# Two projections from un-normalised activations behind three norms of a two-layer decoder trunk, and a reordered start

## The diff under test

Behind norms 1, 2 and 4 the first two units no longer read normed tiles. They multiply the weights with x times the modulation's scale, split into high and low parts (`raw_high`, `raw_low`), while the root is still being made; VectorE multiplies the unit's output in PSUM with the root of each column (`rooted`), and ScalarE adds the weights' product with the shift (`shifted`). That product and the sample columns, whose scale and shift differ by request, come from 24 matmuls of 66 columns for each unit (`samples_and_shift`). The sums of squares and the spreading of the root are placed among these units' matmuls. The third and fourth unit go first through tiles 0 to 3 one after the other, and then share tiles 4 to 7 (`tile_shared_pair`). At the start `cT` alone is loaded ahead of x on SyncE's queue, the ten other tables on ScalarE's queue, and the tables of the recurrence's lambda are computed behind the first chunk of modulations.

```diff
+RAW_HI = {1: (0, 1, 2, 3, 4, 10, 11, 12), 2: tuple(range(KT)), 4: tuple(range(KT, 2 * KT))}
+RAW_LO = {1: (8, 9, 5, 6, 7, 13, 14, 15), 2: tuple(range(KT, 2 * KT)), 4: tuple(range(KT))}
+RAW_ORDER = (1, 2, 4)
+ROOT_ORDER = (3, 0, 1, 2)
+def raw_needed(n, k):
+    return max(r for r in range(KT) for t in (RAW_HI[n][r], RAW_LO[n][r]) if t in (k, KT + k)) + 1
...
-        for dst, src in ((CT, "cT"), (MODB, "mod_b"), (NGAIN, "gains"), (ID, "ident"), (CQ, "mask"),
-                         (RGP, "rg_par"), (H0, "rg_h0"), (KVB, "kv_b"), (EA, "pick_head"), (BM, "req_rows"), (MQ, "pick_q")):
-            sp.dma_start(dst[:], I[src]).then_inc(S["consts"], 16)
+        sp.dma_start(CT[:], I["cT"]).then_inc(S["c_in"], 16)
...
+        def tile_shared_pair(fresh, apart=KT // 2):
+            for k, u in [(k, u) for u in range(2) for k in range(apart)] + [(k, u) for k in range(apart, KT) for u in range(2)]:
+                if k == 0:
+                    pe.wait_ge(split.sem, split.next())
+                    pe.wait_ge(free[u].sem, free[u].next())
+                if u == 0:
+                    pe.wait_ge(fresh.sem, fresh.next())
+                mm = job(u, lambda n: WH[:, u, k * P:(k + 1) * P], lambda n: WL[:, u, k * P:(k + 1) * P], HH, HL, (k,),
+                         first=k == 0, last=k == KT - 1)
+                if k == KT - 1:
+                    mm.then_inc(ready[u], 1)
+        def raw_units(n):
+            def part(u, k, w_, x, tiles_of, first, last):
+                for c, (lo, hi) in enumerate(RAW_PIECES):
+                    o = SLOT[u] + 512 * c
+                    mm = pe.matmul(PS[:, o:o + hi - lo], w_[:, u, k * P:(k + 1) * P], HN[:, tiles_of[n][k], lo:hi],
+                                   start=first, stop=last)
+                return mm
+            def high(u, k):
+                part(u, k, WH, HN, RAW_HI, k == 0, False)
+                part(u, k, WL, HN, RAW_HI, False, False)
+            def low(u, k):
+                return part(u, k, WH, HN, RAW_LO, False, k == KT - 1)
+            def samples_and_shift(u):
+                o = SLOT[u] + 1024 + SEQ - 2 * PC
+                for k in range(KT):
+                    for w_, x in ((WH, HH), (WL, HH), (WH, HL)):
+                        mm = pe.matmul(PS[:, o:o + T - SEQ], w_[:, u, k * P:(k + 1) * P], x[:, k, SEQ:T], start=False,
+                                       stop=k == KT - 1 and x is HL, skip_group_check=True)
+                mm.then_inc(S["raw_shift"], 1)
+            def square_sums():
+                pe.wait_ge(acc.sem, acc.next(KT - 2))
+                acc.next(2)
+                for j in range(4):
+                    pe.matmul(PS[32 * j:32 * j + 32, 3072:3072 + QUARTER], ONES[:, 0:32],
+                              ACC[:, quarter(j):quarter(j) + QUARTER], start=True, stop=True, skip_group_check=True)
+                for u in range(2):
+                    pe.wait_ge(sq.sem, sq.next(1 if u else KT - 1))
+                    for j in range(4):
+                        mm = pe.matmul(PS[32 * j:32 * j + 32, 3072:3072 + QUARTER], ONES[:, 0:32],
+                                       SQ[:, u, quarter(j):quarter(j) + QUARTER], start=False, stop=True,
+                                       skip_group_check=True)
+                mm.then_inc(S["sums_done"], 1)
+            def spread_two(half):
+                if half:
+                    pe.wait_ge(kept.sem, kept.next(2))
+                    kept.next(2)
+                else:
+                    pe.wait_ge(rows_done.sem, rows_done.next())
+                for i in range(2):
+                    j, o = ROOT_ORDER[2 * half + i], 3072 + 512 * i
+                    pe.matmul(PS[:, o:o + QUARTER], ONES[32 * j:32 * j + 1, :], SV[32 * j:32 * j + 1, 2, :],
+                              start=True, stop=True).then_inc(S["rs_psum"], 1)
+            hh.next(KT)
+            his.next()
+            for u in range(2):
+                pe.wait_ge(split.sem, split.next())
+            pe.wait_ge(free[0].sem, free[0].next())
+            for k in range(KT):
+                pe.wait_ge(raw_hi.sem, raw_hi.next())
+                high(0, k)
+                if k == 3:
+                    square_sums()
+            pe.wait_ge(free[1].sem, free[1].next())
+            for k in range(KT // 2):
+                high(1, k)
+                if k % 2:
+                    spread_two(k // 2)
+            for k in range(KT):
+                pe.wait_ge(raw_lo.sem, raw_lo.next())
+                mm = low(0, k)
+            mm.then_inc(S["raw_main"], 1)
+            for k in range(KT // 2):
+                low(1, k).then_inc(S["raw_used"], 1)
+            for k in range(KT // 2, KT):
+                if k == KT // 2 + 1:
+                    pe.wait_ge(samples_in.sem, samples_in.next())
+                    pe.wait_ge(S["raw_scaled"], 2 * RAW_ORDER.index(n) + 1)
+                    samples_and_shift(0)
+                high(1, k)
+                mm = low(1, k)
+                if k < KT - 1:
+                    mm.then_inc(S["raw_used"], 1)
+            mm.then_inc(S["raw_main"], 1)
+            samples_and_shift(1)
...
-                unit_job(0, xh, xl, fresh)
-                unit_job(1, xh, xl)
+                tile_shared_pair(fresh)
                 pairs -= 1
...
-            two_units()
-            up(GC - 1)
+            raw_units(n)
+            up(GC - 1, hn)
             with rounds(pe, NG - 1, {split: 12, free[0]: 8, free[1]: 8, act_chunk: GC}):
...
-        ffn()
-        norm()
-        two_units()
+        ffn(1)
+        raw_units(2)
+        tile_shared_pair(hn)
         pe.wait_ge(S["lf_w"], 16)
         pe.wait_ge(free[0].sem, free[0].next())
         for k in range(KT):
...
+        def raw_high(n, k, tile):
+            act.activation(HN[:, tile, 0:SEQ], X[:, k, 0:SEQ], ACT.Copy, scale=MOD[:, NORMS[n][1] + k, 0:1])\
+               .then_inc(S["raw_hi"], 1)
+        def shifted(u):
+            act.wait_ge(raw_shift.sem, raw_shift.next())
+            act.sem_inc(S["used_act"], 1)
+            act.wait_ge(raw_scaled.sem, raw_scaled.next())
+            o = SLOT[u] + 1024 + TC - 2 * PC
+            chain(act.activation(SHC[:], PS[:, o:o + 2], ACT.Copy))
+            act.activation(two_banks(u), two_banks(u), ACT.Identity, bias=SHC[:, 0:1])
+            act.activation(third_prompt(u), third_prompt(u), ACT.Identity, bias=SHC[:, 0:1]).then_inc(ready[u].sem, 1)
+        def raw_norm(n, beside):
+            roots(own_ready=False)
+            for i, j in enumerate(ROOT_ORDER):
+                act.wait_ge(spread.sem, spread.next())
+                a, b = QUARTER * j, min(QUARTER * j + QUARTER, T)
+                o = 3072 + 512 * (i % 2) + a - quarter(j)
+                act.activation(RS[:, a:b], PS[:, o:o + b - a], ACT.Copy).then_inc(S["act_root"], 1)
...
+            for k in range(KT):
+                act.wait_ge(S["raw_used"], (KT - 1) * RAW_ORDER.index(n) + min(raw_needed(n, k), KT - 1))
+                if raw_needed(n, k) == KT:
+                    act.wait_ge(S["raw_main"], 2 * RAW_ORDER.index(n) + 2)
+                act.wait_ge(tn.sem, tn.next())
+                act.activation(HH[:, k, 0:SEQ], (TQ if n == 2 else TN)[:, k % 2, 0:SEQ], ACT.Identity,
+                               bias=MOD[:, sh + k, 0:1]).then_inc(S["act_hi"], 1)
+                if k in beside:
+                    beside[k]()
+        for dst, src in ((ID, "ident"), (MODB, "mod_b"), (NGAIN, "gains"), (RGP, "rg_par"), (CQ, "mask"),
+                         (H0, "rg_h0"), (KVB, "kv_b"), (EA, "pick_head"), (BM, "req_rows"), (MQ, "pick_q")):
+            act.dma_start(dst[:], I[src]).then_inc(S["consts"], 16)
+        act.wait_ge(S["c_in"], 16)
+        act.activation(SG[:], CT[:], ACT.Sigmoid).then_inc(S["sigmoid"], 1)
         act.wait_ge(S["filled"], 3)
-        act.activation(SG[:], CT[:], ACT.Sigmoid).then_inc(S["sigmoid"], 1)
+        act.wait_ge(S["x_in"], 16)
+        squares()
+        act.wait_ge(S["consts"], 16 * (N_CONSTS - 1))
         chain(act.activation(SPT[:, 0, :], RGP[:, :, 7], ACT.Abs))
         act.activation(SPT[:, 1, :], SPT[:, 0, :], ACT.Exp, scale=-1.0).then_inc(S["lam_exp"], 1)
-        act.wait_ge(S["x_in"], 16)
-        squares()
...
+            raw_norm(n, {0: lambda: shifted(0), 1: lambda: first_up(0), 2: lambda: tap_out(0, 0),
+                         3: lambda: shifted(1), 4: lambda: first_up(1), 5: lambda: tap_out(0, 1)})
...
+        raw_norm(2, {0: lambda: first_key(0), 1: lambda: key_staged(0, 0), 2: lambda: halves_out(0, KSC, 0),
+                     3: lambda: first_key(1), 4: lambda: key_staged(1, 0), 6: lambda: halves_out(1, KSC, 0)})
...
+        def raw_low(n, k, high, low):
+            dve.wait_ge(raw_hi.sem, raw_hi.next())
+            STT(HN[:, low, 0:SEQ], X[:, k, 0:SEQ], MOD[:, NORMS[n][1] + k, 0:1], HN[:, high, 0:SEQ].bitcast(F32),
+                ALU.mult, ALU.subtract).then_inc(S["raw_lo"], 1)
+        def rooted(n, u):
```

(134 more changed lines are left out.)

98 lines of the change are left out of this document (64 added, 34 removed).

## The computation

```python
def _modnorm(x, g, shift, scale):
    n = _rmsnorm(x, g) * (1.0 + scale.astype(jnp.float32)[:, None, :]) + shift.astype(jnp.float32)[:, None, :]
    return n.astype(x.dtype)
...
for l in range(DEPTH):                    # DEPTH = 2
    mod = c_act @ p['mod_w'][l] + p['mod_b'][l]
    sh1, sc1, g1, sh2, sc2, g2 = jnp.split(mod, 6, axis=-1)
    hn = _modnorm(x, p['norm_mix_g'][l], sh1, sc1)
    ...                                   # recurrent block (l = 0) or attention (l = 1) gives out
    x = x + ((1.0 + g1)[:, None, :] * out).astype(x.dtype)
    hn = _modnorm(x, p['norm_ffn_g'][l], sh2, sc2)
    out, fb = _conv_ffn(hn, ffn_buf[l], p['ffn_w_up'][l], p['ffn_conv_w'][l], p['ffn_conv_b'][l], p['ffn_w_down'][l])
    x = x + ((1.0 + g2)[:, None, :] * out).astype(x.dtype)
    if l == N_A_LAYERS - 1:
        hk = _modnorm(x, p['kv_norm_g'], kv_shift, kv_scale)
        proj = hk @ p['kv_w']             # keys, values, forget logits
y = _rmsnorm(x, p['final_norm_g'])
```

## Baseline

| | before |
|---|---|
| time, median of 3 runs | 3135.05 us (3131.7 to 3136.63) |
| time of the profiled execution | 3128.05 us |
| its span | 3126.6 us |
| TensorE busy (PE) | 2976.7 us, 95% |
| VectorE busy (DVE) | 1389.6 us, 44% |
| ScalarE busy (ACT) | 870.7 us, 28% |
| GpSimd busy (POOL) | 1134.3 us, 36% |
| mean granted TensorE clock | 0.977 |

### Its profile

The page is one execution under the profiler, slowest core; times in us unless marked ns, Lnnn a source line. Parts: engine busy times, 40 slices in busy tenths (PEclk is TensorE's granted clock), DMA queues, the critical chain, the costliest instruction groups (busy, mean ns, idle before and its releaser), DMA issues.

```text
span 3126.6 us, 49177 instructions
## 1 busy us (share of the span) xinstructions
PE 2976.7 (95%) x19358; PEld 2782.6 (89%) x19358; DVE 1389.6 (44%) x2015; ACT 870.7 (28%) x1464; POOL 1134.3 (36%) x567
## 2 busy tenths in 40 slices
PE   6999999899999999998999899989899999999996
PEld 4877789899999999997999766648899999999996
DVE  6455761643443444345103365642543434344345
ACT  3233440431221212123212255541340312122122
POOL 1322246333333333332333355534333333333331
PEclk8999999999999999999999899999999999999998
DMA  6776122111111111111534555583111111111111
GB/s 223 249 249 239 52 101 74 47 41 47 40 47 40 47 40 47 41 41 66 164 136 171 145 124 118 163 347 115 47 40 48 40 47 40 47 40 47 40 47 70
DMA packets 100218, 294.62 MB, mean 94 GB/s; under 512 B 15008, under 2 KB 16416, under 8 KB 99856
## 3 DMA queue, kind: packets, MB, share of 16 engines
q1 hardware_dynamic: 86368, 243.53, 23.6%
q10 hardware_dynamic: 13744, 49.61, 4.6%
HBM read 253.00 MB, written 40.10 MB: 94 GB/s over the span
## 4 chain that ended last, share of the span: by engine, by line
PE 45%; issue 28%; POOL 9%; DVE 2%; ACT 1%; DMA 1%; SPq 0%; POOLq 0%; ACTq 0%; DVEq 0%
PE PS L689 36%; POOL WH L625 5%; POOL WL L628 4%; PE PS L1002 2%; PE PS L985 2%; PE PS L969 1%; PE PS L970 1%; PE PS L707 1%; ACT PX L1430 1%; DMA KB<-in_cache_k 0%; PE PS L1016 0%; PE PS L1048 0%; DVE X L2059 0%; DMA Q<-logs 0%; PE PS L971 0%
## 5 line engine op out<-in xcount | busy, mean ns | idle before, releaser
L625 POOL TENSOR_TENSOR WH<-WRAW,ZERO 128x1024 fp32r<-128x1024 f32 x212 | 416.7, 1966 | 1751.8 <-ACTq L1135 1240.7
L689 PE MATMUL PS<-HH,WH 128*128 128x342 f32 (+1 forms) x3120 | 691.8, 330 | 11.4 <-ACT RI L1226 3.8
L689 PE MATMUL PS<-HH,WL 128*128 128x342 f32 (+1 forms) x3120 | 690.3, 329 | 0.0
L689 PE MATMUL PS<-HL,WH 128*128 128x342 f32 (+1 forms) x3120 | 690.0, 330 | 0.0
L689 PEld LDWEIGHTS PS<-HH,WH 128*128 128x128 f32 x3120 | 553.8, 189 | 20.6 <-issue 17.2
L628 POOL TENSOR_TENSOR WL<-WRAW,WH 128x1024 fp32r<-128x1024 f32 x212 | 550.4, 2596 | 16.6
L689 PEld LDWEIGHTS PS<-HL,WH 128*128 128x128 f32 x3120 | 555.3, 190 | 0.0
L689 PEld LDWEIGHTS PS<-HH,WL 128*128 128x128 f32 x3120 | 552.1, 189 | 0.0
L1828 DVE SCALAR_TENSOR_TENSOR FC<-FU,FCW,FC 128x1024 f32<-128x1024 f32 x96 | 240.2, 2502 | 569.8 <-ACT FC L1282 569.8
L689 PE MATMUL PS<-AH,WH 128*128 128x342 f32 (+1 forms) x1152 | 255.0, 329 | 6.9 <-DVE AL L1846 5.0
L1277 ACT ACTIVATE FU<-PS 128x1026 f32<-128x1026 f32 x96 | 98.8, 1029 | 562.9 <-PE PS L689 561.6
(11 more groups left out here) (264 smaller groups left out, 3518.3 us busy)
## 6 DMA issues: line engine op xcount, KB each, us to landing
WRAW<-in_wstream SPq DMA_DIRECT2D x212, 512.0 KB, 3.5
MS<-in_mod_w SPq DMA_DIRECT2D x96, 512.0 KB, 7.0
KB<-in_cache_k SPq DMA_DIRECT2D x32, 512.0 KB, 8.9
VB<-in_cache_v SPq DMA_DIRECT2D x32, 512.0 KB, 7.7
K<-k_split SPq DMA_DIRECT2D x48, 256.0 KB
Q<-q_split SPq DMA_DIRECT2D x48, 256.0 KB
out_kv<-STG ACTq DMA_DIRECT2D x16, 545.0 KB, 3.1
MU<-in_mod_w SPq DMA_DIRECT2D x16, 512.0 KB, 13.3
```

Of the source, the lines that this page charges most:

```text
L625: pool.tensor_tensor(WH[:, u, :], WRAW[:, u, :], ZERO[:].broadcast_to([P, UNIT]), ALU.add).then_inc(hi.sem, 1)
L689: mm = pe.matmul(PS[:, o:o + hi - lo], lhs(n), rhs[:, k, lo:hi], start=first and n == 0 and m == 0, stop=last and n == len(kts) - 1 and m ...
```

## Expected

TensorE was taken to bound the kernel, stalling at each norm on the root and first normed tiles. Winning 9 us at the norms and 3 us at the start made 12 us: 3123 us, range 3108 to 3135.

## On the chip

New time over old: 1.0103, so slower.

The kernel became slower: 3164.32 us (3162.6 to 3168.37) against 3133.38 us (3130.92 to 3136.63), medians of four runs each, a ratio of 1.0103 with a 95% interval of 1.0091 to 1.0116. The forecast of 3123 us had the wrong sign. The profiled execution after spans 3161.2 us, before 3126.6 us: 34.6 us more.

A forecast was written before the change was run, and what follows sets the result against it.

The forecast's parts named there:

- the change fills this time with raw matmuls: At each norm, raw matmuls occupy the 13.6 us TensorE loses there, about 40 us over three norms.
- the waits behind the raw pair: After the raw units, slots come free only after VectorE's root and ScalarE's shift and evacuation: 3 to 5 us a norm.
- a wait for a slot: Third and fourth unit end almost together, so their successor waits for a slot; counted within 3 to 5 us a norm.
- the forecast's other side: Slot waits behind the raw pair reach 10 us a norm, TensorE restarts at lower clock: about 3144 us; slower, chance 0.09.
- The price of the raw pair: Per norm: small matmuls 2.5 us a unit, 3.6 us a pair after shorter banks; root spreading 1.3, sums about as much.
- The gain: At the norms, of 13.6 us some 10 to 11 come back as costs; 3 us a norm, 9 in all, are won.
- The start: At kernel start, the stream begins about 4.5 us earlier, moved lambda tables take back some 1.5: 3 us won.

## Afterwards

### Why the prediction was wrong

The forecast was 3123 us, 12 us faster; the kernel takes 3164.32 us, 31 us slower, 29 us above the top of the range.

**The main cause is a wait that the sum did not have.** The raw units, the first two units on un-normalised activations, were meant to start at once behind the projection. They wait for the split weights of both units before the first matmul. GpSimd can split the second unit's weights only when the projection's last unit has released that buffer, and the two steps take 1.89 + 2.35 us at norm 4. So TensorE stood 4.6 us at norms 1 and 4 and 6.9 us at norm 2, just where it was to be kept busy, and went on at a granted clock of 0.50 for at least 3 us. With this wait alone moved to the second unit, the kernel took 3144.2 us: 20 of the 31 us. The wait could have been foreseen from the diff (two splits are waited for at the head of the raw code) and from the trace of before, where the same split starts at 2218.86 us, as the projection ends, and lasts until 2223.2.

**The step that failed** is "the change fills this time with raw matmuls": it let them follow the projection with no wait, and put the wait at their head at nothing without a reason. It measured 16.1 us at the three norms. A second term was too small: the forecast put the waits behind the raw pair at 3 to 5 us a norm, from one duration, ScalarE's evacuation, and with no list of what the next matmul waits for. They measured 7.1, 10.6 and 7.6 us at norms 1, 2 and 4, 25.3 us instead of 9 to 15. These are:

- The third and fourth unit share the last four tiles and end together. The forecast named this, but expected a wait for a slot and gave it no price of its own; at norms 1 and 4 it is a wait of 3.1 us for their successor's split weights. Ending the two units apart took 7.2 us off the changed kernel; sharing the tiles, put alone into the kernel before, cost it 7.8 us.
- At the fourth normed tile TensorE waits for VectorE's low half, 3.0 us at norms 1 and 4 and 1.3 us at norm 2. That operation takes 1.28 us alone and up to 3.4 us beside GpSimd's splits, which now fall among the normed tiles; in the kernel before, at norm 4, they started behind the last of them. No run isolated what this costs.
- At norms 1 and 4 the fourth unit waits 1.0 and 1.6 us for the second slot, at norm 2 the keys' low halves hold TensorE for 6.6 us there and for 2.7 us ahead of the forget logits.

**The lower clock** was only in the forecast's other side ("waits reach 10 us a norm and TensorE restarts at a lower clock, 3144 us", at 9%). That was the right mechanism behind the raw pair, where the waits came near it; it left out the split, and with it 20 us. The same matmuls are busy 188.6 us in the three norm stages (from one projection's end to the third pair of units behind it) with the waits. In a repaired kernel, with the split waited for late, the last tiles taken unit by unit, and the sums of squares and the keys' work moved, they are busy 179.9 us: 8.7 us went to slow stretches (the mean granted clock of the stages is 0.90 to 0.95 against 0.97 to 0.98).

**The price of the raw pair was right.** Forecast were 3.6 us a norm above the 24.5 us of a normal pair, and 2.6 us for the sums and the spreading. In the repaired kernel the pair at norm 4 takes 31.4 us to the next pair's first matmul (2217.87 to 2249.23). Of these 2.8 us are sums and spreading, and 28.5 us the pair, 4.0 above 24.5. TensorE's busy time in the three stages rose by 10.2 us, less than three times that; the kernel before ran 34 us of its stages at a granted clock of 0.50, the repaired kernel 10 us. The 24 small matmuls take 2.6 us (from 577.97 to 580.57 us at norm 1), forecast 2.5.

**The gain was too high even without these waits.** Of the 13.6 us that the two units behind a projection took above their 24.5 us of matmuls, the forecast won 3 us a norm. The repaired kernel took 3127.6 us, 0.14% under before. Its three norm stages took 198.7 us against 198.0: 9.5 us less idle, 10.2 us more work. At norm 4 its raw pair was done 6.8 us sooner than the normed pair of before (31.4 against 38.2 us), but the next pair then took 32.1 us instead of 24.1: waits of 3.2 us for a tile, 1.1 for a slot and 1.9 for weights, 6.2 us where 3 to 5 were forecast, and a slow restart. With raw units kept at norm 2 alone the kernel took 3128.6 us, so no gain from them is seen at the other two norms. The limit behind the raw pair is the chain of VectorE and ScalarE (root, shift, tiles, evacuation): leaving out 13.9 us of small matmuls saved at most 4.2 us, because TensorE then waited 5.15 us at norm 1 for a slot that ScalarE had yet to empty.

**The start** gained nearly what was forecast where the stream begins, 2.4 to 2.6 us at the first projection against 3. What of it reaches the end is open: the new start in the kernel before gave 3132.07 us against 3132.79, with an interval from 4.1 us faster to 1.9 us slower. The forecast took an early lead for a lead at the end without a reason.

Put together: waits 26 to 32 us above the forecast (16.1 at the head, 10 to 16 behind the pair), 8.7 us of slow stretches and up to some 2 us of the start make 35 to 43 us, of the 43 us between the forecast change of −12 and the measured +31.

What stays open: where the repaired kernel's 3 to 5 us come from, since its norm stages show none of them. The new start, which it shares, may be the source, but no run tells.

### What to carry to other kernels

Put the wait for a buffer in front of its first reader, not at the head of the block: here, with two buffers, the second one's refill began only when the block before had ended. Work moved into a gap must be priced by what it asks of all engines and by the order in which it gives buffers and slots back; let two units end apart, so that their successors' weights can be prepared in turn. Where a gap is set by a chain on other engines, extra TensorE work there must be less than the waiting it replaces: here, with the avoidable waits repaired, 10.2 us of work replaced 9.5 us of waiting.

### What was not expected of the hardware

GpSimd's splits slow VectorE beside them. Timelines of VectorE and GpSimd in the changed kernel at norm 4:

```profile
2284.02 3.38 DVE L1811 SCALAR_TENSOR_TENSOR HL<-TN,MOD,HH 128x1024 fp32r<-128x1024 f32 x1
...
2288.63 1.28 DVE L1811 SCALAR_TENSOR_TENSOR HL<-TN,MOD,HH 128x1024 fp32r<-128x1024 f32 x1
```

```profile
2283.09 3.22 POOL L647 TENSOR_TENSOR WL<-WRAW,WH 128x1024 fp32r<-128x1024 f32 x1
```

The first low half begins inside the split (2283.09 to 2286.31) and ends at 2287.40, about 1.1 us behind the split's end; alone, the same operation takes 1.28 us. So it is not slowed down but held: it goes on when the split is done. All through the changed kernel, the 92 taps of 128x1024 that begin inside a GpSimd split end 1.08 to 1.09 us behind that split, whether they take 2.55 or 3.36 us in all. An operation that begins before the split keeps its time, and the split is the longer one: at 2279.98 us a low half takes 1.28 us, and the split that begins at 2280.27 takes 2.74 us instead of 1.89. The Trainium skill, page "SBUF — State Buffer", section "Who interferes with whom", says that a VectorE instruction with two SBUF inputs contends with a GpSimd instruction that reads SBUF. The trace agrees. Small operations pay most: where the weight buffers were handed to GpSimd earlier, a tap of 64 columns went from 0.28 to 2.41 us, of which all but the last 0.1 us is the rest of a split.

Handing GpSimd its work earlier therefore made the kernel slower: the split was early, but VectorE's taps of the convolution, on which the feed-forward block's gate waits, were late, and the kernel took 3145.1 us. A kernel without the early hand-over, otherwise different only in the order of the keys' work at norm 2, took 3132.3; by their ratios to the kernel before they are 0.4% apart.
